# Differential attention: rope's exchange of halves by four VectorE products instead of a TensorE product, and three score banks

## What was changed

The product with the exchange matrix goes, and with it its bank. VectorE multiplies by the sine table in four products of 32 partitions, each of which reads one half and writes the other half's partitions; the sign moves into the sine table (a factor of each partition in the activation that makes it). The four products stand directly behind `plain`. Scores go round three banks, so a score product waits for the exponential of three score products before it, where it was two. GpSimd's square of an older head moves between its cosine product and its sum.

```diff
+ROPE_HALVES = ((0, 32), (32, 0), (64, 96), (96, 64))
+def score_bank(n, c):
+    return 2 + (2 * n + c) % 3
...
 def pe_diff(k, e, w):
-    def rope(h, which):
-        ...
-        e.matmul(k.bank[7 if h == 0 else 4][:, :], k.rotate[:, :], k.rope_plain[:, which, :], start=True, stop=True).then_inc(k.S["rope_rotated"], 1)
     def heads():
...
-                for _ in range(2):
-                    yield next(steps)
-                if pending:
-                    rope(*pending.pop())
-                for _ in range(3):
-                    yield next(steps)
-                yield from steps
+                yield from feature(qk_projection(h, which))
...
     def first_projections():
...
-                rope(0, 0)
-                rope(0, 1)
     def scores(n):
-            b, rows = 2 + c, slice(64 * c, 64 * (c + 1))
-            w.wait_ge(k.S["attn_exp"], 2 * (n - 1) + c + 1)
+            b, rows = score_bank(n, c), slice(64 * c, 64 * (c + 1))
+            w.wait_ge(k.S["attn_exp"], 2 * n + c - 2)
...
 def act_diff(k, e, w):
-                e.activation(out[:, :], out[:, :], ACT.Sin).then_inc(k.S["rope_sin"], 1)
+                if which == 0:
+                    w.wait_ge(k.S["diff_tables_loaded"], 32)
+                e.activation(out[:, :], out[:, :], ACT.Sin, scale=k.rope_sign[:, 0:1] if which == 0 else 1.0).then_inc(k.S["rope_sin"], 1)
...
 def dve_diff(k, e, w):
     def rope(h, which):
-        w.wait_ge(k.S["rope_rotated"], 2 * h + which + 1)
+        w.wait_ge(k.S["bank_read"], projections[qk_projection(h, which)].evacuated)
         w.wait_ge(k.S["rope_sin"], 2)
         if h:
             w.wait_ge(k.S["rope_summed"], 2 * (h - 1) + which + 1)
-        e.tensor_tensor(k.rope_turned[:, which, :], k.bank[7 if h == 0 else 4][:, :], k.rope_sin[:, :], MUL).then_inc(k.S["rope_sin_part"], 1)
+        for to, of in ROPE_HALVES:
+            e.tensor_tensor(k.rope_turned[to:to + 32, which, :], k.rope_plain[of:of + 32, which, :], k.rope_sin[of:of + 32, :],
+                            MUL).then_inc(k.S["rope_sin_part"], 1)
     def heads():
...
-                for _ in range(2):
-                    yield next(steps)
                 split = pending.pop() if pending else None
-                if split:
-                    rope(*split)
-                for _ in range(3):
+                for _ in range(5):
                     yield next(steps)
                 if split:
                     rope_split(*split)
...
                 plain(h, which)
+                rope(h, which)
                 pending.append((h, which))
...
 def pool_diff(k, e, w):
-    def rope(h, which):
+    def rope(h, which, between=lambda: None):
...
         e.tensor_tensor(x, k.rope_plain[:, which, :], k.rope_cos[:, :], MUL).then_inc(k.S["rope_cos_part"], 1)
+        between()
         w.wait_ge(k.S["rope_cos_part"], done + 1)
-        w.wait_ge(k.S["rope_sin_part"], done + 1)
+        w.wait_ge(k.S["rope_sin_part"], len(ROPE_HALVES) * (done + 1))
         e.tensor_tensor(x, x, k.rope_turned[:, which, :], ADD).then_inc(k.S["rope_summed"], 1)
...
-        rope(h, 1)
-        if h > 1:
-            square(h - 2)
+        rope(h, 1, lambda: square(h - 2) if h > 1 else None)
```

More of the change, by code:

```diff
@@ L151 @@
 pool_band_by_act pool_band_by_dve pool_mixed pool_first_gained pool_first_by_dve pool_first_by_pool norm_product norm_product_sum
-positions_loaded diff_tables_loaded rope_chain rope_sin rope_plain rope_rotated rope_cos_part rope_sin_part rope_summed
+positions_loaded diff_tables_loaded rope_chain rope_sin rope_plain rope_cos_part rope_sin_part rope_summed
 diff_lam diff_lam_exp diff_stats diff_mixed diff_out diff_squares diff_sub_sum diff_scaled_by_pool diff_scaled_by_dve
@@ L303, in diff_tiles @@
         self.diff_v = self.tile("diff_v", [P, TT, D], F32, inner)
-        self.rotate = self.tile("rope_rotate", [P, P], F32, inner)
+        self.rope_sign = self.tile("rope_sign", [P, 1], F32, inner)
         self.rope_cos = self.tile("rope_cos", [P, T], F32, inner)
@@ L1932, in pe_diff @@
     feature = lambda i, at_six=None: pe_feature(k, e, w, projections[i], k.x_hi, k.x_lo, k.S["x_lo_ready"], X_FROM["diff"], at_six)
-    started, pending = [0], []
-    def rope(h, which):
[L1936 to L1939, removed]
-        e.matmul(k.bank[7 if h == 0 else 4][:, :], k.rotate[:, :], k.rope_plain[:, which, :], start=True, stop=True).then_inc(k.S["rope_rotated"], 1)
+    started = [0]
     def heads():
@@ L1944, in heads @@
             for which in range(2):
-                steps = feature(qk_projection(h, which))
-                for _ in range(2):
-                    yield next(steps)
-                if pending:
-                    rope(*pending.pop())
-                for _ in range(3):
-                    yield next(steps)
-                yield from steps
+                yield from feature(qk_projection(h, which))
                 if which == 0:
                     started[0] = h
-                pending.append((h, which))
                 yield
-        rope(*pending.pop())
         started[0] = DIFF_HEADS
@@ L1969, in first_projections @@
             yield from pe_tokens(k, e, w, projections[2 + half], 512, X_FROM["diff"])
-            if half == 0:
-                w.wait_ge(k.S["column_mean"], ROW_OF["diff"] + 1)
-                rope(0, 0)
-                rope(0, 1)
             yield
@@ L1999, in values @@
             w.wait_ge(k.S["diff_out"], h - 1)
-        if (h, t) == (1, 0):
-            w.wait_ge(k.S["rope_sin_part"], 2)
         for j in range(TT):
@@ L2091, in exponentials @@
             w.wait_ge(k.S["diff_mixed"], n - 2)
-        e.activation(k.diff_probs[:, n % 3, c, :], k.bank[2 + c][:, :], ACT.Exp, bias=k.diff_stats[:, 1, h, t, c:c + 1], scale=scale,
+        e.activation(k.diff_probs[:, n % 3, c, :], k.bank[score_bank(n, c)][:, :], ACT.Exp, bias=k.diff_stats[:, 1, h, t, c:c + 1], scale=scale,
                      accum_out=k.diff_stats[:, 2, h, t, c:c + 1]).then_inc(k.S["attn_exp"], 1)
@@ L2193, in plain @@
         if h:
-            w.wait_ge(k.S["rope_rotated"], 2 * (h - 1) + which + 1)
+            w.wait_ge(k.S["rope_sin_part"], len(ROPE_HALVES) * (2 * (h - 1) + which + 1))
             w.wait_ge(k.S["rope_cos_part"], 2 * (h - 1) + which + 1)
@@ L2225, in heads @@
                 plain(h, which)
+                rope(h, which)
                 pending.append((h, which))
                 yield
-        split = pending.pop()
-        rope(*split)
-        rope_split(*split)
+        rope_split(*pending.pop())
         started[0] = DIFF_HEADS
@@ L2253, in highest @@
         w.wait_ge(k.S["attn_scores"], 2 * n + c + 1)
-        e.tensor_reduce(k.diff_stats[:, 0, h, t, c:c + 1], k.bank[2 + c][:, :], AX.X, ALU.max).then_inc(k.S["diff_stats"], 1)
+        e.tensor_reduce(k.diff_stats[:, 0, h, t, c:c + 1], k.bank[score_bank(n, c)][:, :], AX.X, ALU.max).then_inc(k.S["diff_stats"], 1)
         w.wait_ge(k.S["diff_stats"], 2 * (2 * n + c) + 1)
@@ L2367, in pool_diff @@
     w.wait_ge(k.S["units_used"], k.before("diff"))
-    e.dma_start(k.rotate[:, :], k.dram["rope_rotate"]).then_inc(k.S["diff_tables_loaded"], 16)
+    e.dma_start(k.rope_sign[:, :], k.dram["rope_sign"]).then_inc(k.S["diff_tables_loaded"], 16)
     e.dma_start(k.lam_in[:, :, :], k.dram["diff_lam"]).then_inc(k.S["diff_tables_loaded"], 16)
@@ L2563, in shape_constants @@
     inv = np.float32(ROPE_THETA) ** (-np.arange(0, 64, 2, dtype=np.float32) / np.float32(64))
[L2564 to L2569, removed]
+    sign = np.where(np.arange(P) % 64 < 32, 1.0, -1.0)
     f = lambda a: np.ascontiguousarray(a, np.float32)
     return {"ret_decay": f(ret.transpose(1, 0, 2)), "level_mask": mask, "alibi": f(alibi), "cmp_bias": f(bias),
-            "cmp_valid": f(valid), "pool_band": band, "inv_freq": f(np.tile(inv, 4)[:, None]), "rope_rotate": rot,
+            "cmp_valid": f(valid), "pool_band": band, "inv_freq": f(np.tile(inv, 4)[:, None]), "rope_sign": f(sign[:, None]),
             "ident": np.eye(P, dtype=np.float32), "ones": np.ones((P, 1), np.float32)}
```

## The program it belongs to

```python
def _rope(x, cos, sin):
    ...
    x1, x2 = jnp.split(xf, 2, axis=-1)
    return jnp.concatenate([x1 * c - x2 * s, x2 * c + x1 * s], axis=-1).astype(x.dtype)

def _diff_attention(x, w_qkv, lq1, lk1, lq2, lk2, subln, w_o, cos, sin, layer_idx):
    ...
    q, k, v = jnp.split(x @ w_qkv, 3, axis=-1)
    q = _rope(q.reshape(b, s, 2 * h, dh), cos, sin).reshape(b, s, h, 2, dh) * (dh ** -0.5)
    k = _rope(k.reshape(b, s, 2 * h, dh), cos, sin).reshape(b, s, h, 2, dh)
    ...
        sc = jnp.einsum('bqhce,bkhce->bhcqk', qb, k).astype(jnp.float32)
        p = jax.nn.softmax(sc, axis=-1)
        a = p[:, :, 0] - lam * p[:, :, 1]
        return jnp.einsum('bhqk,bkhe->bqhe', a.astype(v.dtype), v)
    ...
    o = _rms_norm(o, subln, DIFF_SUBLN_EPS) * (1.0 - lam_init)
    return o.reshape(b, s, h * 2 * dh) @ w_o
```

## Where the time went without the edit

| | |
|---|---|
| median of 3 runs | 2599.76 us (2597.18 to 2600.12) |
| profiled execution | 2594.54 us, span 2592.6 us |
| TensorE (PE) busy | 2470.1 us, 95% |
| VectorE (DVE) busy | 1225.8 us, 47% |
| ScalarE (ACT) busy | 862.5 us, 33% |
| GpSimd (POOL) busy | 450.5 us, 17% |
| chain that ended last | PE 85%, DVE 5%, POOL 3%, ACT 3% |

### Its profile

How to read it: one execution, slowest core, us unless ns; L and a number is a source line. 1 busy time by engine, 2 the same in 40 slices (tenths; PEclk the granted TensorE clock), 3 DMA queues, 4 the chain that set the end, 5 groups by cost and what they waited for, 6 DMA issues and landing times.

```text
span 2592.6 us, 28324 instructions
## 1 busy us (share of the span) xinstructions
PE 2470.1 (95%) x11428; PEld 1954.1 (75%) x11428; DVE 1225.8 (47%) x1869; ACT 862.5 (33%) x1358; POOL 450.5 (17%) x390
## 2 busy tenths in 40 slices
PE   8989999999997888999999989999999989999998
PEld 6878788888885555688888878888877767888886
DVE  5743444333334454443333355554346775555522
ACT  5323332222244444332222342222234444322221
POOL 1210011110014555211110131110011221111100
PEclk9999999999988888999999989999999999999999
DMA  4122122233241110122223212322222111223222
GB/s 145 53 70 73 49 98 90 90 96 97 92 149 35 37 37 19 49 95 91 91 96 103 95 48 96 98 92 92 93 89 73 41 33 59 90 96 98 88 95 69
DMA packets 60034, 207.46 MB, mean 80 GB/s; under 512 B 7968, under 2 KB 8224, under 8 KB 59520
## 3 DMA queue, kind: packets, MB, share of 16 engines
q1 hardware_dynamic: 57456, 193.37, 22.9%
q0 software_dynamic: 2448, 12.29, 1.4%
HBM read 203.53 MB, written 2.10 MB: 79 GB/s over the span
## 4 chain that ended last, share of the span: by engine, by line
PE 85%; DVE 5%; POOL 3%; ACT 3%; issue 2%; DMA 1%; POOLq 0%; SPq 0%; DVEq 0%; ACTq 0%
PE bank L391 23%; PE bank L392 23%; PE bank L393 23%; PE bank L441 1%; POOL nsa_probs L1724 1%; PE bank L443 1%; PE bank L442 1%; ACT nsa_probs L1467 1%; POOL square_sum L509 1%; PE bank L1329 1%; PE bank L1365 1%; PE bank L1985 1%; PE bank L2003 1%; PE bank L1309 1%; PE bank L1347 1%
## 5 line engine op out<-in xcount | busy, mean ns | idle before, releaser
L391 PE MATMUL bank<-x_hi,weight_hi 128*128 128x512 f32 x1824 | 749.0, 411 | 19.0 <-DVE x_lo L633 9.0
L392 PE MATMUL bank<-x_hi,weight_lo 128*128 128x512 f32 x1824 | 728.9, 400 | 0.0
L393 PE MATMUL bank<-x_lo,weight_hi 128*128 128x512 f32 x1824 | 728.1, 399 | 0.0
L375 DVE TENSOR_TENSOR weight_lo<-weight_raw,weight_hi 128x1024 fp32r<-128x1024 f32 (+3 forms) x372 | 461.6, 1242 | 537.5 <-ACT weight_hi L367 537.2
L367 ACT ACTIVATE weight_hi<-weight_raw 128x1024 fp32r<-128x1024 f32 (+3 forms) x372 | 381.1, 1025 | 455.6 <-PE bank L393 396.8
L391 PEld LDWEIGHTS bank<-x_hi,weight_hi 128*128 128x128 f32 x1824 | 347.9, 191 | 132.6 <-issue 41.3
L393 PEld LDWEIGHTS bank<-x_lo,weight_hi 128*128 128x128 f32 x1824 | 347.3, 190 | 84.8
L392 PEld LDWEIGHTS bank<-x_hi,weight_lo 128*128 128x128 f32 x1824 | 348.4, 191 | 80.6 <-issue 3.1
L509 POOL TENSOR_TENSOR square_sum<-square_sum,square 128x512 f32<-128x512 f32 x55 | 80.6, 1465 | 650.4 <-ACT square L500 648.7
L1724 POOL TENSOR_SCALAR nsa_probs<-nsa_probs,nsa_stats 128x384 f32<-128x384 f32 (+3 forms) x128 | 136.7, 1085 | 145.1 <-DVE nsa_stats L1601 145.1
L1467 ACT ACTIVATE nsa_probs<-nsa_probs,nsa_stats 128x384 f32<-128x384 f32 (+3 forms) x128 | 70.5, 551 | 88.7 <-DVE nsa_stats L1582 88.7
(11 more groups left out here) (371 smaller groups left out, 3575.7 us busy)
## 6 DMA issues: line engine op xcount, KB each, us to landing
weight_raw<-in_weights SPq DMA_DIRECT2D x332, 512.0 KB, 3.5
weight_raw<-in_weights SPq DMA_DIRECT2D x32, 384.0 KB, 3.1
cmp_w<-in_cmp_w POOLq DMA_DIRECT2D x2, 2048.0 KB, 8.5
nsa_bias<-in_alibi POOLq DMA_DIRECT2D x8, 512.0 KB, 3.9
residual<-in_x SPq DMA_DIRECT2D x8, 256.0 KB, 5.6
out<-weight_raw SPq DMA_DIRECT2D x6, 256.0 KB, 2.1
weight_raw<-in_weights SPq DMA_DIRECT2D x4, 304.0 KB, 2.7
ret_decay<-in_ret_decay POOLq DMA_DIRECT2D x1, 1024.0 KB, 5.2
```

The costliest lines, as they stand in the source:

```text
L375: e.tensor_tensor(k.w_lo[u % SLOTS][:, 0:n * c], k.raw[:, u % SLOTS, 0:n * c], k.w_hi[u % SLOTS][:, 0:n * c].bitcast(F32), SUB).then_inc(k ...
L391: e.matmul(bank, hi[:, i, :], x_hi[:, at, :], start=(at == 0), stop=False)
L392: e.matmul(bank, lo[:, i, :], x_hi[:, at, :], start=False, stop=False)
L393: product = e.matmul(bank, hi[:, i, :], x_lo[:, at, :], start=False, stop=(at == p.tiles - 1))
```

## Timing with the edit

The kernel now needs 0.79% more time.

The changed kernel takes 2619.06 us (median of 4 runs, 2617.69 to 2623.02) against 2599.78 us (4 runs) on the same chip: the ratio is 1.0079, 95% interval 1.0061 to 1.0096. It is 0.8% slower; 2591.5 us had been forecast, with a range up to 2602 us.

What follows compares the result with a forecast made beforehand. TensorE was taken to set the pace, with VectorE becoming second limit. Keeping 9 to 12 of an ideal 16 us in the heads, less costs at head 0 and the end, gave about 8 us less: 2591.5 us, range 2582 to 2602.

Steps and rivals of the forecast that it cites:

- The VectorE load of the heads: Middle of the differential-attention stage: three more products of 0.68 us, fourteen times, 28.6 us, bring VectorE to 158 to 164 us.
- a window 8 us longer than the heads: The 170 us in mid-stage that the forecast started from: TensorE busy 162.40 us, VectorE 123.30 us.
- The collision with GpSimd: Sine products on VectorE run beside GpSimd's cosine product: perhaps 0.4 to 0.9 us more each time.
- The first projections and the tail: Head 0's two ropes delay weight splits, 2 us net on TensorE; last chain 1 to 2 us longer, partly paid back.
- ideal 16 us: Gain in the heads: fourteen rotations off TensorE, 11.9 us, plus most of the 5.9 us wait for the keys' low part.
- the third score bank would hide much of the block of four products: In the heads, a score waits for an exponential one step older, so 9 to 12 of 16 us are kept.
- should go: First scores of a head: most of their 5.9 us wait for the keys' low part goes, rope not awaiting TensorE's third step.
- The sentence on the slower side: VectorE beside GpSimd limits every head, delaying maximum and mix, about 1 us a head beyond TensorE's saving: 2607 us; slower 0.16.
- The rivals: Other causes weighed after the traces: GpSimd collision alone, third bank or new score order, place directly behind the scaling; no chances given.

## Review

### Why the prediction was wrong

**The cause.** The change put three more VectorE products of 0.68 us ahead of the low part of each query and key, and the low part of a key is what a head's first scores wait for. With one product of 128 partitions in place of the four of 32 (the exchange of halves left out), all else as changed, the kernel took 2575.1 us; with the four it took 2619.06 us. The kernel before took 2599.78 us, and 2596.85 us beside the copy with one product. So the rest of the change was worth about 22 us, and the added products cost 44 us (42 us by the ratios to the kernel before). The kernel before, with nothing changed but its sine product done four times, slowed from 2596.85 to 2634.77 us.

**How it costs time.** In one head of the changed kernel VectorE worked without a pause from the scaling of the key to its low part, 11.1 us (2009.03 to 2020.10). TensorE had finished the next projection 7.5 us after that scaling began (2016.57) and stood idle for 3.59 us. With one product, in a like head, the low part was done after 7.6 us (2016.68 to 2024.29), before TensorE had finished its projection, and TensorE did not wait. Over the six heads with such a wait TensorE stood idle for 21.1 us in this way. Behind each wait TensorE ran for some us at the lower of its clock levels, 1.2 GHz (the granted clock is 0.51 from 2020.16 to 2026.60): a sequence that takes 4.54 us at 2.4 GHz took 6.0 to 7.4 us. All in all TensorE was idle for 24.4 us of the heads with four products and 2.0 us with one, and busy for 155.06 and 141.57 us; together that is the 35.9 us by which the heads of the two kernels differ.

**What was right.** The VectorE load of the heads was forecast at 158 to 164 us and measured at 164.0, in part by luck: the work in the heads rose by 43 us (from 120.92), where 34 to 41 had been allowed, and the forecast started from a window 8 us longer than the heads. Four products of 32 partitions cost as much each as one of 128 (0.68 us). The collision with GpSimd was forecast at 0.4 to 0.9 us a block of four and measured a little above that, at 1.0 (3.81 against 2.83 us). The first projections and the tail were put at 3 to 4 us longer together, less a little, and became 3.1 us longer, though not as divided: 0.8 us where 2 were expected, and 2.3 us where 1 to 2 were. The gain without the added products was there too: 18.4 us in the heads with one product, against 16 expected.

**The step that failed.** The prediction saw 158 to 164 us of VectorE work in about 155 us of heads, but let it cost only 4 to 7 us: it kept 9 to 12 of an ideal 16 us, because the third score bank would hide much of the block of four products. In the heads the added products cost 35.9 us. The third bank did help, by 16 us (with two banks the changed kernel took 2634.72 us), but it frees scores of waits for exponentials; the first scores of a head wait for the keys, which no score bank changes. The prediction had named the wait for the low part of the keys as one that "should go", as the rope no longer waits for TensorE; it looked at what the chain of rope, sum and split waits for, not at what stands ahead of it in VectorE's order. This wait went from 5.9 to 28.2 us, 21.1 us of it in the heads. The forecast's own load was a warning, since work of 158 to 164 us leaves little room to shorten heads that had taken 162.0 us. But the load is not the measure of the loss: with the four products put back to where the single product had stood, VectorE had only 148.54 us of work in the heads, and they took 183.4 us.

**What was left out.** The price of a wait on TensorE's clock. The granted clock of the heads fell from 0.99 to 0.92, and TensorE's busy time stayed at 155 us (154.69 before) though 13 to 14 rotations of 0.85 us were gone; with one product it was 141.57 us. So some 13 us of the loss are products at half clock, not waits. The sentence on the slower side had the direction (VectorE the limit in every head) with 1 us a head; it was about 2.5 us a head net. Also left out was what already held the low part back in the kernel before: in one head VectorE stood idle for 2.47 us one instruction ahead of it, for GpSimd's square of an older head, which came behind the rope's sum. The change moved the square ahead of the sum. So part of the 22 us may come from the square's new place, or from the third bank, and not from the rotation; no run tells these apart.

**The rivals.** The collision with GpSimd is a smaller part: with the cosine product put behind the sine products the kernel took 2612.0 us, 7 us less (5 us by the ratios), though part of the collision only moved to the mix. The place directly behind the scaling is not the cause: with the four products put back to where the single product had stood, the kernel took 2618.65 us. How the loss divides between the query's block and the key's block was not tried, nor what three more products would cost that stand in VectorE's order but that the sum does not wait for.

### What to carry to other kernels

Moving work from the busiest engine to one that is busy "only" 75% of a stretch is a trade of spans, not of shares: add the moved work to that engine, take the saving from the stretch, and see whether the load still fits. A load that fits is not enough, though: here 148.5 us of VectorE work in heads that had lasted 162 us still made them 183 us, because the added work stood on the way to an instruction that the busiest engine waits for. So look at what stands between a chain's first and last instruction in the order of its engine; a wait on TensorE cost its length here (2.8 to 4.6 us) and then 1.5 to 2.8 us of products at half clock. And count a VectorE product by its columns, not its partitions: a product of 32 partitions and 512 columns took 0.68 us, as one of 128 did, so four products of a quarter of the partitions are four times the work.

### What the runs showed of the hardware

VectorE and GpSimd took turns here where both read two operands from SBUF, whole instructions at a time. GpSimd's product started beside the first sine product and took 1.79 us instead of 1.29; the second sine product ended 0.54 us after it and took 1.67 us instead of 0.68. The Trainium skill says so on the page "SBUF — State Buffer", section "SBUF: two separate sides": the port pair that the two engines share is an exclusive lock, held for the whole instruction; the rows agree.

The four products, where GpSimd does not hold one up, start 0.71 to 0.72 us apart, each 0.03 us after the end of the one before (2038.93 and 0.69 us, then 2039.65). The maximum of all partitions that follows the older head's scaling starts 0.60 us behind it, 0.09 us before its end (2013.60 and 0.69 us, then 2014.20). So products that step from one group of 32 partitions to another did not overlap at their ends here; that the step is the reason, no run shows by itself. The Trainium skill has this on the page "VectorE: DVE Perf Modes", section "Two Vector instructions with no wait between them": an instruction that starts in another group of 32 partitions than the one before begins only when all earlier ones have finished; the rows agree.
